# Order of the head pairs in the prompt attention: tile by tile, or two pairs of a long tile and two of a short one in turn

**Profile.** The page is one execution under the profiler, slowest core; times in us unless marked ns, Lnnn a source line. Parts: engine busy times, 40 slices in busy tenths (PEclk is TensorE's granted clock), DMA queues, the critical chain, the costliest instruction groups (busy, mean ns, idle before and its releaser), DMA issues.

```text
span 2140.8 us, 23579 instructions
## 1 busy us (share of the span) xinstructions
PE 1997.9 (93%) x7670; PEld 1105.0 (52%) x7670; DVE 972.6 (45%) x2561; ACT 562.8 (26%) x1136; POOL 617.2 (29%) x792
## 2 busy tenths in 40 slices
PE   8999999999999999998999798999999999999980
PEld 6786645666656665565454363444444444444430
DVE  4373465999755551240355543333323332333326
ACT  2224553661666630130223000111111111111112
POOL 0051000011210001101223253455555455545534
PEclk9999999999999999999999899999999999999995
DMA  5040212110100012024211403999999999999994
GB/s 184 3 46 5 62 40 99 40 50 0 32 19 2 1 45 55 19 94 126 111 67 53 155 30 113 362 374 372 374 380 376 374 372 375 378 374 373 372 336 176
DMA packets 130467, 365.09 MB, mean 171 GB/s; under 512 B 34641, under 2 KB 82514, under 8 KB 112594
## 3 DMA queue, kind: packets, MB, share of 16 engines
q1 hardware_dynamic: 105250, 289.80, 36.0%
q0 software_dynamic: 23328, 72.90, 13.1%
q10 hardware_dynamic: 1808, 1.33, 0.2%
HBM read 310.82 MB, written 53.04 MB: 170 GB/s over the span
## 4 chain that ended last, share of the span: by engine, by line
PE 54%; DMA 19%; DVE 9%; issue 7%; POOL 6%; ACT 3%; POOLq 0%; SPq 0%; DVEq 0%; ACTq 0%
DMA arena<-x_d,tid 17%; PE psum L606 11%; PE psum L747 8%; PE psum L765 6%; PE psum L621 4%; POOL arena L1259 3%; ACT arena L1307 3%; PE psum L428 3%; PE psum L818 2%; POOL acc_d L1253 2%; DVE arena L2236 2%; PE psum L682 2%; PE psum L701 2%; PE psum L463 2%; PE psum L474 2%
## 5 line engine op out<-in xcount | busy, mean ns | idle before, releaser
L1307 ACT ACTIVATE arena<-psum 128x512 f32<-128x512 f32 (+8 forms) x641 | 285.1, 485 | 1162.5 <-PE psum L883 436.0
L883 PE MATMUL psum<-arena 128*128 128x512 f32 x1088 | 486.1, 600 | 32.4 <-DVE arena L2236 25.9
L883 PEld LDWEIGHTS psum<-arena 128*128 128x128 f32 x1088 | 201.8, 190 | 273.9 <-issue 273.9
L1259 POOL DMA_INDIRECT arena<-x_d,tid x276 | 265.6, 962 | 83.2 <-issue 71.1
L897 PE MATMUL psum<-arena 128*128 128x512 f32 x544 | 244.7, 592 | 0.5 <-ACT arena L1307 0.5
L606 PE MATMUL psum<-arena 128*128 128x384 f32 (+1 forms) x768 | 239.7, 471 | 0.1
L2242 DVE TENSOR_TENSOR arena<-arena,psum 128x256 f32<-128x256 f32 x68 | 28.6, 421 | 462.6 <-ACT arena L1307 462.6
L606 PEld LDWEIGHTS psum<-arena 128*128 128x128 f32 x768 | 144.2, 190 | 95.4 <-issue 11.4
L747 PE MATMUL psum<-arena 128*128 128x384 f32 (+1 forms) x576 | 178.9, 474 | 5.9 <-DMA arena<-in_w_attn_proj 5.9
L2236 DVE STREAM_TRANSPOSE arena<-arena 128x256 f32<-128x256 f32 x272 | 150.2, 610 | 55.2 <-DMA arena<-x_d,tid 54.2
L897 PEld LDWEIGHTS psum<-arena 128*128 128x128 f32 x544 | 103.3, 190 | 130.3 <-issue 129.6
(11 more groups left out here) (306 smaller groups left out, 2265.3 us busy)
## 6 DMA issues: line engine op xcount, KB each, us to landing
arena<-in_w_exp_gu SPq DMA_DIRECT2D x69, 2048.0 KB, 10.4
arena<-in_w_exp_down SPq DMA_DIRECT2D x68, 1024.0 KB, 10.8
arena<-in_w_in SPq DMA_DIRECT2D x24, 512.0 KB, 4.5
arena<-in_x_prompt SPq DMA_DIRECT2D x10, 512.0 KB, 4.3
arena<-x_d,tid POOLq DMA_INDIRECT x276, 10.0
arena<-in_w_glu SPq DMA_DIRECT2D x16, 256.0 KB, 4.9
arena<-in_w_attn_proj SPq DMA_DIRECT2D x16, 256.0 KB, 4.5
arena<-in_w_out SPq DMA_DIRECT2D x1, 4096.0 KB, 13.0
```

The source lines that it names most:

```text
L883: last = mm(psum[:, 2, :], xgT[u][:, k, :], ewg[u][:, k, :], start=k == 0, stop=k == DK - 1)
L1259: pool.indirect_dma_start(xg[u][:, g, :], None, x1_d.rearrange("t (a f) -> (t a) f", a=4), bass.IndirectOffsetOnAxis(ap=tid[u][:, g:g + 1] ...
L1307: return act.activation(dst, src, fn, **kw)
```

**Starting point.**

| | us |
|---|---|
| median of three runs | 2145.34 |
| the profiled execution | 2142.77 |
| its span in the profile | 2140.8 |
| TensorE busy | 1997.9 |
| VectorE busy | 972.6 |
| ScalarE busy | 562.8 |
| prompt attention: first logits to first matmul of `gate_attention` | 630.87 to 775.01 |

**Reference program.**

```python
score = jnp.where(visible[None], score, -jnp.inf)
_, sel = lax.top_k(score, n_sel)
...
logits = jnp.einsum("bqgrd,bqngd->bqgrn", qg, kg).astype(f32) * HEAD_DIM ** -0.5
logits = jnp.where(ok[:, :, None, None, :], logits, -jnp.inf)
prob = jax.nn.softmax(logits, axis=-1).astype(v.dtype)
o = jnp.einsum("bqgrn,bqngd->bqgrd", prob, vg)
```

**Change tried.**

```diff
-        ATT = [(i, hp_) for i in range(NT) for hp_ in range(NH // 2)]
+
+        ATT = [(i, 2 * m + e) for j in range(4) for m in range(2) for i in (7 - j, j) for e in range(2)] + \
+            [(NT - 1, hp_) for hp_ in range(NH // 2)]
```

**After the run.** New time over old: 1.0047, so close to no change.

The change makes the kernel slower by 0.47%: median 2154.15 us of six runs (2151.24 to 2157.47) against 2144.63 of six (2141.27 to 2145.65), ratio 1.0047 with a 95% interval of 1.0034 to 1.0060. Timed once more on another occasion it gave 1.0048 (1.0022 to 1.0073). So about 9.5 us are lost where 7.9 were forecast; 2154.15 stands against a forecast of 2150.7 and a range of 2144 to 2156.

The account below looks back on a forecast made before the run. TensorE, busy 93% of the span, was taken as the bound, order deciding only its waits and clock. Terms +11.5 - 2.7 + 0.9 - 3.0 + 0.9 + 0.3 = +7.9 us on 2142.77 gave 2150.7, range 2144 to 2156.

Parts of the forecast that it names:

- main term: Prompt attention, short block before long: TensorE idles for banks VectorE has not yet masked; +11.5 us.
- seven joints, banks not yet masked: Seven short-to-long places: 2.27 us each at four, 1.32 at two, 1.09 at one; 12.8, or 10.4, taken as 11.5.
- bank wait between tiles 3 and 4 gone: Old order's one TensorE wait for masks, between tiles 3 and 4, disappears: 1.0 us won.
- waits for ScalarE and others from 645 on: TensorE's waits after 645: half of 2.7 us for ScalarE goes (1.35), plus 0.3 of other small waits.
- start: longer first masks and softenings: Tile 7 first: first transposes 4.2 us later, 3.45 of it moved work, 0.8 to 0.9 lost; +0.9 us.
- clock at the start: TensorE's low clock at the start ends sooner once tile 7's dense work begins: -3.0 us, between -5 and -2.
- softening of the last item: End of prompt attention: last item's second-head softening waits behind the second copy; +0.9 us, between 0.4 and 1.3.
- clock falls at the joints: Rival: stalls at short-to-long places also lower TensorE's clock, +3 to +5 us, 2154 to 2157; chance 0.17.
- The reading that the second head takes the whole time: Logits at short-to-long places: last head runs alone, taking a pair's whole time; total 12.8 us, against 10.4 otherwise.
- The second chain, on ScalarE: Same places: ScalarE's copy and two long softenings would cost some 1.5 us at each of the first four without bank waits.
- main case: Whole kernel slower by 4 to 10 us; chance 0.55.
- The rival on the other side: Banks masked before the short step's tail ends, so the 11.5 us vanishes: sum -3.6, 2139.2 us; chance 0.10.

Follow-up runs that it names:

- first run: Changed kernel, but VectorE's odd turn masks item n+2 before scaling items n-3 and n-2: ratio to the kernel before 1.0013, median 2145.44 us.
- blocks of four: Changed kernel with all four pairs of a tile together, tiles in order 7, 0, 6, 1, 5, 2, 4, 3: ratio to the kernel before 1.0035.
- filling the holes: Changed kernel plus extra 512-column TensorE matmuls at the first four short-to-long places: ratio to the kernel before 1.0079 with four each, 1.0060 with two.

**Why the prediction was right, point by point.**

The main term and its cause were right. That the sum is only 0.5 us off in the stage is partly luck: four other terms were missed by 0.8 to 2.9 us each, two of them upwards and two downwards.

| term | forecast us | in the first profile us |
|---|---|---|
| seven joints, banks not yet masked | +11.5 (10.4 to 12.8) | +12.3 |
| bank wait between tiles 3 and 4 gone | -1.0 | -1.0 |
| waits for ScalarE and others from 645 on | -1.7 | -2.5 |
| start: longer first masks and softenings | +0.9 | +2.6 |
| clock at the start | -3.0 (-5 to -2) | -5.6 with a small wait |
| softening of the last item | +0.9 | +0.9 |
| first weights | +0.3 | 0 |
| clock falls at the joints | 0 (a rival: 3 to 5) | +2.9 |
| small stretches not placed | | -1.1 |
| sum | +7.9 | +8.4 |

- *The joints.* Right in place, in number and in size. 8.06 us are idle time ahead of L670; 4.2 are the longer logits, 0.60 at each of the seven (656.78 to 657.80 is 1.02 in place of 0.43). The reading that the second head takes the whole time was the better one, as the row at 680.84 had suggested. The first run showed the cause, by taking the order of VectorE away; the blocks of four showed that the price is per joint.
- *The second chain, on ScalarE.* Forecast as waiting behind the first with "some 1.5 us at each of the first four places"; the first run laid it open with 1.78, 1.36, 1.35 and 0.93.
- *The start.* The first transposes came at 6.97 in place of the forecast 6.6, 4.62 later than before. The step that failed here is "0.8 to 0.9 is lost", twice. It took a pair of logits of 128 columns at 0.25, an eighth of 1024 columns, where one takes 0.43: so only 3.0 of the 4.62 is moved work, not 3.45, and 1.6 is lost. And it left out three waits in a row in step 0, 0.34, 0.28 and 0.37: no other work covers the first copy, and the next two copies stand behind a softening of 1024 each. Before, no item of tile 0 had that. Together that is 2.6.
- *The clock at the start.* The fall came at the same place (632 to 636, PEclk 0.62) and the clock was back in the next slice, while TensorE had only logits at the pace of the masks to do. So nearly all that the low clock cost before was won, not 3.0 of it. What it cost before varies: low for 13.7 us in one profile, 10.2 in the other, and 6.8 in the one with only the masks exchanged.
- *The clock at the joints.* The main case put this at nothing, and that step failed. The prediction had named a granted clock of 0.5 after 650 as a sign that it is wrong, and the sign is there, in all three profiles of the changed kernel (the slice 660 to 664 of the second one reads 0.50). The rival was given 0.17 and came true in mechanism, at a lower size than it was priced: two falls, 2.9 us, and with three falls, one of them twice as long, a stage 3 us longer still. The main case held in its sum because the clock gave back at the start 2.6 more than forecast, nearly what it took at the joints; that is luck. (The rival's price of 3 to 5 on 2150.7 gives 2153.7 to 2155.7, not the 2157 written there.) The rule of the Trainium skill that was named for it ("TensorE: Matmul & The Clock Gate", "A second HAM failure mode: psum-queue depth-cycling") agrees with these profiles in part: low stretches come right behind idle time from bank waits, but behind seven of the twelve waits of 1.59 us and behind neither of the two in the blocks of four. With VectorE masking first none comes, though TensorE is idle for 1.78, 1.36 and 1.35 us there. So what decides whether the clock falls at a joint stays open, and that filling the holes would give the time back was not shown.
- *ScalarE's waits inside the blocks* fell from 3.0 to 0.5 us, and that is partly the low clock: where the step behind a joint was slow, TensorE did not have to wait. In the first run, without the falls, the first items of tile 6 wait 0.46 and 0.24 again; without these 0.7 the term is -1.8, as forecast.
- *The end.* 0.87 us ahead of the last L684, forecast 0.9. The weights were asked for 7.0 us ahead of L749 (777.48 to 784.47), not 6.2, and that is enough with 0.6 for the issue and 4.9 to landing.
- *The rival on the other side*, banks free in time, is out: its point of decision was 0.6 us a joint, and 2.2 were paid at the first four.

The stage gives 8.4 us of the 9.5 in the medians; with the second profile of each kernel it is 12.5, with the third of the changed one 9 to 10. So the stage is enough for the whole loss, within the scatter of the clock.

**What to carry to other kernels.**

In a pipeline that works two items ahead, alternate long and short items only after asking what stands in front of the long item's work on each engine: here a scaling that had to wait for the matmuls of the current step stood ahead of a mask whose inputs were ready, and a short step has no work to cover that. Put the work that frees another engine's buffers ahead of work that still has to wait; it cost nothing in either order here, and took back most of the loss. And when TensorE is 97% busy in a stage, a better balance of the others has at most the missing 3% to give.

**What the runs showed that was not expected.**

- The sample attention, with no instruction changed, has three lengths, about 53.7, 57.5 and 60.2 us, at a mean granted clock of 0.90, 0.82 and 0.76. Two profiles of one kernel can differ by 7 us there, as much as the change itself.
- Low stretches of the clock came right behind idle times of 1.6 us, though not behind each: two, three and two at the seven joints in three profiles, none at the three joints of the blocks of four, and none behind waits of 1.35 to 1.78 us for ScalarE.
- At the start of the old order, with the thin steps of tiles 0 and 1, the clock is low for 6.8 to 13.7 us in four profiles; in the runs with two items of tile 7 or all long tiles ahead of them, these steps run at the full clock.
- A matmul of 512 columns in float32 with all 128 rows took 0.91 us, recorded as two passes of 0.45. Two such matmuls of 64 rows each, the two heads of one pair of logits, took 1.06 together, not twice 0.91.
